# An encoder trunk on eight cores: channel weights in tiles of 8 KB rows, pool sums in the projection, wider V rows

### Which function is being tuned?

```python
proj = h @ w_in[i]                                   # q, k, v | pool input c | gate logits
attn_b = dilated_attention_branch(q, k, v) @ w_attn_out[i]   # dilations 1, 4, 16
pool_b = multiscale_pool_branch(c, w_pool[i], pool_scale[i]) @ w_pool_out[i]
# centred means of 2, 4, 8, 16 tokens minus c, one width for each group of 128 channels
mixer = (g_a * attn_b + g_b * pool_b) @ w_o[i]
h = layer_norm(DN_ALPHA * h + mixer, ...)
ffn = gated_conv_ffn(h, w_up[i], conv_w[i], conv_b[i], w_down[i])   # 1024 -> 2*2816 -> 1024
ple = (p[i] @ w_ple[i]) * jax.nn.sigmoid(h @ w_ple_gate[i])
h = layer_norm(DN_ALPHA * h + ffn + ple, ...)
```

### What was edited?

The weights w_up, w_ple_gate and w_down are laid out by the host as tiles [128, 8 x 512], cast piecewise into DRAM in the same layout, and loaded with one contiguous row of up to 8 KB per partition. The window sums move from the mixer into the projection, right behind the matmuls that make c: the adds run on GpSimd in the first layer and on VectorE in the second, the last step on VectorE in both; their result is stored in bf16 (`pgd`), and the mixer loads that in place of c. V is kept with 256 values for each token and head pair, so that a row is 512 bytes, and stored in two halves per block. The first pair of w_up tiles and the first token block of the channel stage are requested in the last mixer block. Some buffers move, among them the sine table of the second layer; three more projection weights of the second layer are requested before the channel stage ends. No casts are issued in attention any more, two instead of three in each channel block of the first layer, and others at other places.

```diff
-    ("w_o", 1024, 1024), ("w_up", 1024, 2 * DFF), ("w_down", DFF, 1024), ("w_ple", 256, 1024),
-    ("w_ple_gate", 1024, 1024),
+    ("w_o", 1024, 1024), ("w_ple", 256, 1024),
 ]
+TILED = {"w_up": 12, "w_ple_gate": 2, "w_down": 6}
+
+
+def _tiles(n, w):
+
+    out = np.zeros((TILED[n], 128, KC, 512), np.float32)
+    if n == "w_up":
+        for t in range(12):
+            c0 = 512 * (t // 2) + (DFF if t % 2 == 0 else 0)
+            wid = min(512, DFF - 512 * (t // 2))
+            tile = w[:, c0:c0 + wid].reshape(KC, 128, wid).transpose(1, 0, 2)
+            out[t].reshape(128, KC * 512)[:, 0:KC * wid] = tile.reshape(128, KC * wid)
+    elif n == "w_ple_gate":
+        for t in range(2):
+            out[t] = w[:, 512 * t:512 * t + 512].reshape(KC, 128, 512).transpose(1, 0, 2)
+    else:
+        for t in range(6):
+            half, piece = divmod(t, 3)
+            cnt = min(8, NFF - 8 * piece)
+            out[t, :, 0:cnt] = w[1024 * piece:1024 * piece + 128 * cnt, 512 * half:512 * half + 512].reshape(cnt, 128, 512).transpose(1, 0, 2)
+    return out.reshape(TILED[n], 128, KC * 512)
...
-        cd = nc.dram_tensor("cd", [512, S], F32, kind="Internal").ap()
+        pgd = nc.dram_tensor("pgd", [512, S], BF16, kind="Internal").ap()
...
-        vd = nc.dram_tensor("vd", [S, 6, 192], BF16, kind="Internal").ap()
+        vd = nc.dram_tensor("vd", [S, 6, 256], BF16, kind="Internal").ap()
...
+        def plan_tiles(lst, n, l_):
+            for t in range(TILED[n]):
+                for c0 in range(0, tlen(n, t), 2048):
+                    c1 = min(tlen(n, t), c0 + 2048)
+                    lst.append((wt[n][l_, t, :, c0:c1], wtf[n][l_, t, :, c0:c1], ("wb", n, l_, t, c0)))
...
-        wr = [at("wr%d" % s, o_, [128, KC, 512], BF16, lambda s=s: ("wr", s)) for s, o_ in enumerate((2560, 10752, 18944, 27136, 35328, 65024))]
+        wr = [at("wr%d" % s, o_, [128, KC, 512], BF16, lambda s=s: ("wr", s)) for s, o_ in enumerate((97792, 105984, 148992, 22624, 30816, 39008))]
...
-        sinb = at("sinb", 204992, [128, 2, TB], F32, lambda s: ("sinb", s), (2,))
+        sinbs = [at("sinb%d" % i, o_, [128, 2, TB], F32, lambda s, i=i: ("sinb%d" % i, s), (2,)) for i, o_ in enumerate((207616, 143456))]
...
-                    srcv = bass.AP(tensor=srcv.tensor, offset=srcv.offset, ap=[(1152 * d, 128), (1152 * step, cnt), (1, 192)])
+                    srcv = bass.AP(tensor=srcv.tensor, offset=srcv.offset, ap=[(1536 * d, 128), (1536 * step, cnt), (1, 256)])
...
+            weng = "pool" if l == 0 else "dve"
+
+            def window(b, gi):
+
+                w = 2 << gi
+                ck, pk = ("cext", gi), ("pgst", gi)
+                nout = 520 if b == NB - 1 else 512
+                last_ = 528
+                if b == NB - 1:
+                    last_ = 536
+                    sc.op(weng, lambda e: e.memset(cext[:, gi, 528:536], 0.0), writes=[ck])
+                src, skey = cext[:, gi, :], ck
+                dsts = [(sA, "sA"), (sB, "sB")]
+                step_, n, di = 1, last_, 0
+                while step_ < w:
+                    n2 = n - step_
+                    dt_, dk_ = dsts[di % 2]
+                    di += 1
+                    sc.op(weng, lambda e: e.tensor_tensor(out=dt_[:, 0:n2], in0=src[:, 0:n2], in1=src[:, step_:step_ + n2], op=ALU.add),
+                          reads=[skey], writes=[dk_])
+                    src, skey, n, step_ = dt_[:, :], dk_, n2, step_ * 2
+                st = 8 - w // 2
+                sc.op("dve", lambda e: e.scalar_tensor_tensor(out=pgst[:, gi, 0:nout], in0=src[:, st:st + nout], scalar=1.0 / w,
+                                                              in1=cext[:, gi, 8:8 + nout], op0=ALU.mult, op1=ALU.subtract),
+                      reads=[skey, ck], writes=[pk])
...
+                sc.dma("pool", mask_bd, mask_d, writes=[("wb", "mask")])
...
-                for i in range(2, 7):
+                for i in range(4, 7):
...
-                    sc.op("act", lambda e: e.activation(out=cst[:, gi, :], in_=bk[:], func=AF.Copy), reads=[bkey], writes=[(ck_, gi // 2)])
+                    ck = ("cext", gi)
+                    if b == 0:
+                        sc.op("act", lambda e: e.activation(out=cext[:, gi, 0:16], in_=bk[:, 0:16], func=AF.Copy, scale=0.0), reads=[bkey], writes=[ck])
+                    else:
+                        sc.op("act", lambda e: e.activation(out=cext[:, gi, 0:16], in_=cext[:, gi, 512:528], func=AF.Copy), reads=[ck], writes=[ck])
+                    sc.op("act", lambda e: e.activation(out=cext[:, gi, 16:528], in_=bk[:], func=AF.Copy), reads=[bkey], writes=[ck])
+                    window(b, gi)
                     step()
...
+                if b < NB - 1:
+                    sc.dma("sp", pgd.rearrange("(t p) s -> p t s", p=128)[:, :, lo:hi], pgst[:, :, o_:o_ + hi - lo],
+                           reads=[("pgst", gi) for gi in range(4)], writes=[("pgd", b)])
...
+                    if c % 2:
+                        sc.dma("sp", vd.rearrange("(c p) u n -> p c (u n)", p=128)[:, 4 * b + c - 1:4 * b + c + 1, :],
+                               vst[:, c - 1:c + 1].rearrange("p c u n -> p c (u n)"), reads=[("vst", c - 1), ("vst", c)], writes=[("vd", b, c // 2)])
...
+            def load_pg(b):
+                sc.dma("sp", pg[:], pgd.rearrange("(t p) s -> p t s", p=128)[:, :, b * TB:(b + 1) * TB],
+                       reads=[("pgd", q) for q in range(b, min(b + 2, NB))], writes=[("pg", gi) for gi in range(4)])
...
-            for gi in range(4):
-                when(90 + gi, lambda gi=gi: window(0, gi))
...
-                if ui % 12 == 8:
-                    issue_cast(early_casts if l == 0 else late_casts, 1, [])
...
+            def wload(wname, t, width=512):
+                s_ = nring[0] % 6
+                nring[0] += 1
+                n_ = tlen(wname, t)
+                sc.dma("sp", wr[s_][:, 0:n_ // width, 0:width], wt[wname][l, t, :, 0:n_].rearrange("p (k n) -> p k n", n=width),
+                       reads=tkeys(wname, l, t), writes=[("wr", s_)])
+                return s_
...
-                        for gi in {1: (0, 1), 2: (2,), 3: (3,)}.get(oc, ()):
-                            window(b + 1, gi)
-                        if oc == 4 and b + 2 < NB:
-                            load_c(b + 2)
...
-                            issue_cast(early_casts, 2, [])
+                            issue_cast(early_casts if early_casts else late_casts, 2, [], 0 if early_casts else n_late - n_late_mid)
                     elif oc in (2, 5):
-                        issue_cast(late_casts, 2, [])
+                        issue_cast(late_casts, 3, [])
+                    if b == NB - 1 and oc == 1:
+                        first[0] = (wload("w_up", 0, 512), wload("w_up", 1, 512))
+                    if b == NB - 1 and oc == 4:
+                        load_block(0)
                 if nxt:
                     mix()
+                    if b + 2 < NB:
+                        load_pg(b + 2)
...
-            load_block(0)
-            first = {}
-            for i in (0, 4):
...
-                    if l == 0 and i % 7 == 3:
+                    if l == 0 and i in (3, 14):
...
-                        load_wq(l + 1, 1)
+                        for i in range(1, 4):
+                            load_wq(l + 1, i)
```

More of the change, by code:

```diff
@@ L178, in build_program @@
         wb = {n: nc.dram_tensor(n + "_b", [L, k, c], BF16, kind="Internal").ap() for (n, k, c) in WEIGHTS}
+        wtf = {n: din(n, [L, t, 128, KC * 512]) for n, t in TILED.items()}
+        wt = {n: nc.dram_tensor(n + "_t", [L, t, 128, KC * 512], BF16, kind="Internal").ap() for n, t in TILED.items()}
         cosd = din("cosT", [128, S])
@@ L254, in plan, with tlen, tkeys @@
             lst.extend(ps)
+        def tlen(n, t):
+            if n == "w_up":
+                return KC * min(512, DFF - 512 * (t // 2))
+            return 512 * min(8, NFF - 8 * (t % 3)) if n == "w_down" else KC * 512
+        def tkeys(n, l_, t):
+            ks_ = [("wb", n, l_, t, c0) for c0 in range(0, tlen(n, t), 2048)]
+            assert all(q in sc.lastw for q in ks_), (n, l_, t)
+            return ks_
+        def plan_tiles(lst, n, l_):
[3 more added lines that the diff above has]
+                    lst.append((wt[n][l_, t, :, c0:c1], wtf[n][l_, t, :, c0:c1], ("wb", n, l_, t, c0)))
         plan(early_casts, "w_in", 0, 3840, 4352)
@@ L258, in build_program @@
         plan(early_casts, "w_o", 0, 0, 1024)
[L259 to L262, removed]
+        plan_tiles(early_casts, "w_up", 0)
         plan(early_casts, "w_ple", 0, 0, 1024)
-        plan(early_casts, "w_ple_gate", 0, 0, 1024)
-        plan(early_casts, "w_down", 0, 0, 1024)
+        plan_tiles(early_casts, "w_ple_gate", 0)
+        plan_tiles(early_casts, "w_down", 0)
         for c0_ in (0, 384, 768, 1152, 1536, 1920, 2304, 2816, 3840, 4352):
@@ L270, in build_program @@
         n_late_mid = len(late_casts)
```

(170 more changed lines are left out.)

92 lines of the change are left out of this document (24 added, 68 removed).

### What did one profiled run look like?

The page is one execution under the profiler, slowest core; times in us unless marked ns, Lnnn a source line. Parts: engine busy times, 40 slices in busy tenths (PEclk is TensorE's granted clock), DMA queues, the critical chain, the costliest instruction groups (busy, mean ns, idle before and its releaser), DMA issues.

```text
span 4778.5 us, 70509 instructions; the slowest of 8 cores (4737.5 to 4778.5 us)
## 1 busy us (share of the span) xinstructions
PE 4147.9 (87%) x20520; PEld 1952.9 (41%) x20520; DVE 2944.1 (62%) x3994; ACT 2308.6 (48%) x3461; POOL 1384.5 (29%) x1224
## 2 busy tenths in 40 slices
PE   4997868898689999989989988788885999999997
PEld 1443333333244444444444443333332544444443
DVE  4772346876547776666753214587764677777766
ACT  3665534444435555554533355244544455555544
POOL 0000005555323333333320000255452333333332
PEclk7998889899789999999999998899997999999999
DMA  8889867532467787877776697544215666666573
GB/s 159 220 202 194 146 136 154 124 98 71 126 183 191 209 223 195 227 190 205 198 205 183 164 208 167 126 98 119 99 48 172 195 206 204 202 206 206 166 220 125
DMA packets 708821, 808.88 MB, mean 169 GB/s; under 512 B 80608, under 2 KB 621408, under 8 KB 705152
## 3 DMA queue, kind: packets, MB, share of 16 engines
q1 hardware_dynamic: 630240, 694.48, 50.7%
q0 software_dynamic: 50128, 67.94, 10.3%
q10 hardware_dynamic: 28080, 41.94, 2.5%
HBM read 702.08 MB, written 228.49 MB: 195 GB/s over the span
## 4 chain that ended last, share of the span: by engine, by line
PE 64%; DMA 12%; SPq 7%; DVE 7%; issue 5%; ACT 3%; POOL 2%; DVEq 0%; ACTq 0%; POOLq 0%
PE bank L152 64%; SPq L152 7%; DMA wr<-w_up_b 4%; DVE hfD L152 2%; DVE varD L152 1%; DMA wr<-w_down_b 1%; DMA KT<-pd 1%; DMA sinb<-sinT 1%; DMA rz<-rzd 1%; DMA zd<-acc 1%; DMA rzd<-zt 1%; DVE sga L152 1%; DMA hfD<-hA 1%; DMA vd<-vst 1%; DMA hBb<-ybD 1%
## 5 line engine op out<-in xcount | busy, mean ns | idle before, releaser
L152 PE MATMUL bank<-hbE,wr 128*128 128x458 bf16 (+3 forms) x7488 | 1517.6, 361 | 187.8 <-DMA wr<-w_up_b 176.6
L152 PEld LDWEIGHTS bank<-hbE,wr 128*128 128x128 bf16 x7488 | 735.0, 99 | 948.4 <-issue 246.9
L152 POOL TENSOR_TENSOR gT<-yg,yv 128x456 bf16<-128x456 f32 (+1 forms) x396 | 456.5, 1153 | 1037.4 <-PE bank L152 749.8
L152 DVE SCALAR_TENSOR_TENSOR yv<-bank,cw_s,yv 128x456 f32<-128x456 f32 (+1 forms) x792 | 545.3, 689 | 228.9 <-ACT yv L152 130.3
L152 PE MATMUL bank<-gT,wr 128*128 128x456 bf16 (+1 forms) x3168 | 634.5, 356 | 6.3 <-DMA wr<-w_down_b 4.8
L152 DVE SCALAR_TENSOR_TENSOR yg<-bank,cw_s,yg 128x456 f32<-128x456 f32 (+1 forms) x792 | 547.3, 691 | 92.6 <-PE bank L152 23.1
L152 PE MATMUL bank<-hbA,wq 128*128 128x512 bf16 x2048 | 460.0, 385 | 52.0 <-DVE m L152 31.3
L152 PEld LDWEIGHTS bank<-gT,wr 128*128 128x128 bf16 x3168 | 309.0, 98 | 309.5 <-issue 13.2
L152 ACT ACTIVATE yv<-bank,cw_s 128x456 f32<-128x456 f32 (+1 forms) x396 | 286.7, 724 | 201.1 <-PE bank L152 197.9
L152 ACT ACTIVATE yg<-yg 128x456 f32<-128x456 f32 (+1 forms) x396 | 230.2, 581 | 302.2 <-DVE yg L152 290.3
L152 PE MATMUL bank<-hbD,wga 128*128 128x512 bf16 x1024 | 271.1, 409 | 68.2 <-POOL hbD L152 50.1
(11 more groups left out here) (129 smaller groups left out, 5242.0 us busy)
## 6 DMA issues: line engine op xcount, KB each, us to landing
wr<-w_up_b SPq DMA_DIRECT2D x180, 1024.0 KB
wr<-w_down_b SPq DMA_DIRECT2D x72, 1024.0 KB
wr<-w_ple_gate_b SPq DMA_DIRECT2D x36, 1024.0 KB
hfD<-hA SPq DMA_DIRECT2D x32, 1024.0 KB
hB<-hfD SPq DMA_DIRECT2D x32, 1024.0 KB
hfE<-hB SPq DMA_DIRECT2D x16, 1824.0 KB
wr<-w_down_b SPq DMA_DIRECT2D x36, 768.0 KB
w_up_b<-w_up POOLq DMA_DIRECT2D x44, 512.0 KB, 14.1
```

The costliest lines, as they stand in the source:

```text
L152: getattr(eng, fn[0])(*fn[1], **fn[2]).then_inc(sem, inc)
```

### What were the times without the change?

| what | value |
| --- | --- |
| time, median of 3 (lowest, highest) | 4753.21 us (4751.44, 4759.47) |
| profiled execution: its time, its span | 4780.08 us, 4778.5 us |
| spans of the cores | 4737.5 to 4778.5 us |
| busy: TensorE, VectorE, ScalarE, GpSimd | 4147.9, 2944.1, 2308.6, 1384.5 us |
| DMA | 808.88 MB in 708821 packets, 169 GB/s |
| chain that ended last | PE 64%, DMA 12%, SP queue 7%, DVE 7%, issue 5% |

### What happened to the run time?

Slower: a run takes 0.99% more time than it did.

| | before | with the change |
| --- | --- | --- |
| time, median of five executions | 4753.21 us | 4812.27 us |
| lowest and highest of those in the ratio | 4751.44, 4759.97 us | 4797.44, 4812.27 us |
| ratio, 95% interval | | 1.0099 [1.0077, 1.0121] |
| span of the profiled core | 4778.5 us | 4810.6 us |
| DMA packets, MB | 708821, 808.88 | 412437, 804.55 |

The kernel became slower by about 1%. The table cuts the profiled core's span at the first TensorE instruction of each stage.

The account below looks back on a forecast made before the run. TensorE, busy 87% of the span, was taken to pace the kernel, leaving about 630 us idle to win. 4753 - 135 - 70 - 25 + 32 = 4555, set at 4570 us for gain returned by other waits; range 4470 to 4690.

Parts of the forecast that it names:

- First projection, +32 us forecast: First layer's projection: GpSimd's ten adds per block make VectorE, already busy with normalization, wait in order; plus 32 us.
- I add 4 us per block: First projection: allowance for VectorE waiting on GpSimd's adds, an estimated 12 us per block; plus 32 us in all.
- a way to slower, 4840 us: First projection VectorE-bound behind GpSimd, plus 13 us in eight blocks; w_up waits stay, mixer waits move to GpSimd; slower 0.07.
- Channel stages, -135 us forecast: Channel stages: w_up waits of 176.6 us mostly go through 8 KB rows and earlier first pair; 40 us kept, minus 135.
- should mostly go: Channel stage starts: TensorE's waits for w_up tiles mostly vanish, with longer rows and the first pair requested during the last mixer block.
- Mixer stages, -70 us forecast: Both mixers: pool sums leave VectorE, some 17 us of a 61 us block; half of TensorE's idle time goes, minus 70 us.
- Transitions, -25 us forecast: Stage transitions: earlier-free sine buffer and 512-byte V rows shorten waits on m (31.3 us) and attention's operands; minus 25 us.
- The second projection, forecast at 0: Second layer's projection: VectorE has room for the window sums, so no change in time, 0 us.

### Why was the prediction wrong?

The forecast was 4570 us: 135 us less in the channel stages, 70 less in the mixers, 25 less at transitions, and 32 more in the first projection. Measured were 4812 us. The main cause is the first projection, which grew by 169 us on the profiled core, from 389 to 558 us, while all the rest shrank by 137 us. The pool sums were put between the steps of the next block's normalization. That made a round trip through three engines, each of which takes its instructions in program order: ScalarE's copy of c, GpSimd's adds, VectorE's subtraction, VectorE's normalization step, ScalarE's output of that step, then ScalarE's next copy. VectorE stood idle for 4.9 to 7.9 us before each subtraction, with the normalization step behind it. The round took 6 to 10 us for each of four groups per block, and a block went from 45.3 to 68.3 us. With the subtraction and the store of its result moved behind the block, each sum in a buffer of its own and all adds kept, the first projection took 446 us and the kernel 0.983 of the time of before, instead of 1.010. In the second layer, where the same sums run at the same place with no normalization beside them, TensorE was busy for 234 of 235 us from the second block on.

**First projection, +32 us forecast, +169 measured.** The step that failed was "I add 4 us per block"; it was 23. The prediction saw that VectorE must wait for GpSimd's adds in its program order, but priced the wait against VectorE's free time. It did not follow what stands behind VectorE: ScalarE's output of the normalization step, and behind that, in ScalarE's order, the next copy of c that starts the next chain. So the waits of the four groups added up instead of overlapping. It also looked for the limit in a busy engine, and there was none: VectorE was busy for 167 of 330 us, less than the 222 us before. With the adds left out the block still took 56.3 us; with them on VectorE 64.3 us. The prediction also named a way to slower, 4840 us: an extra 13 us a block with VectorE bound behind GpSimd, and nothing won in the channel stages and the mixers. It had the place right, the size too small and the other terms wrong, for those stages won 109 us together; that its total is near the measured one is luck.

**Channel stages, -135 us forecast.** The waits for w_up tiles fell by 70 us (176.6 to 106.6), and the two stages by 55.6 and 14.1 us on the profiled core. The waits inside the first layer's stage, past its start, did go: from 59 to 8 us (the sum over the stage less the waits of its first block). The step that failed was that the waits at the stage starts "should mostly go". They stayed, 99 us of 111. The change requests the first pair of tiles earlier, and that pair had only 8 us of the waits, which went. The other 102 us were, before the change as after it, for the third and fourth pairs: they are requested on SP's queue behind stores that wait for the last mixer block's normalization. Longer rows did not help there: from the request of the third pair to its first matmul it took 10.8 us before and 10.4 us after. With these stores on another queue all waits for w_up tiles fell to 23 us, none of them at a stage start, and the kernel to 1.000 of the time of before. Which of the longer rows, the longer cast rows and the fewer casts ended the waits inside the stage was not tried.

**Mixer stages, -70 us forecast.** They shrank by 9 and 31 us on the profiled core. In the first, the second and third block had a mean granted clock there of 0.81 and 0.78, and on one other core 0.80 and 0.78; the remaining six show 0.90 or more in these stretches, and their first mixer shrank by 17 to 30 us. In the four experiments it took 530 to 537 us, 22 to 29 us less than before. The term was mis-sized: half of TensorE's idle time was to go with the sums, and 40 us of the 70 went. VectorE's work fell as forecast (from some 53 to 37 us a block), but TensorE's wait for GpSimd's bf16 copies (`hbD`) is what it was, 49.9 us after 50.1: the sums were not what ended that wait.

**Transitions, -25 us forecast.** The two attention stages shrank by 29 and 9 us; the waits for their operands fell from 29.7 to 23.6 us (K) and from 22.6 to 10.5 us (V). Wider V rows and the casts that left attention were not tried apart. The wait for `m` stayed, 32.2 after 31.3 us. The step that failed is the assumption that the sine table's buffer held it. At the start of the second projection VectorE waited 24.8 us for the cosine table and 3.2 us for the sine table before the change, 19.8 and 4.9 us after it. Both are requested on SP's queue behind weight loads that waited up to 19.2 and 21.0 us for TensorE; the two weights more (not three) that the change requests early stand in the same order there. The sine table's new place is, besides, that of a buffer whose store to DRAM ends just then. The second projection, forecast at 0, grew by 12 us. In its first block TensorE now waits 4.4 us for a copy of c, which waits for a store of the stage before, and 8.7 us for copies of V, which wait for GpSimd to clear their buffer.

### What carries over to other kernels?

When work is put between the steps of another chain, follow the new chain through the order of every engine it touches until it comes back to the first: if the same engine both starts the new work and ends the old step, each round is paid in full, although no engine is busy. Give the intermediate result a buffer of its own and put the consumer behind the other chain's steps. Before requesting something earlier, look which request the waits are for and what stands before it on its queue: one that stands behind a store that waits is as late as the store.

### What was not expected of the hardware?

In the first projection VectorE's float32 instructions with two SBUF inputs took 683 to 694 ns alone. With the subtraction moved behind the block, those beside GpSimd's adds took up to 1.55 us, and the adds of 521 to 527 columns went from 1.06 us to means of 1.28 to 1.46 us; in this stage that showed only once the order no longer kept the two engines apart. The kernel before has it in the mixer: VectorE's add of 128x527 took 1197 ns there, with GpSimd busy for 185 of 325 us, and 706 ns in the second projection after the change, with GpSimd busy for 9 of 235 us. The Trainium skill names such contention in "GPSIMD Engine Reference", section 1, Specifications: the two engines share SBUF interfaces and contend for VectorE instructions with two SBUF inputs. The traces agree with it: in the first mixer of the kernel after, where GpSimd is busy for 272 of 518 us, VectorE's products with one input in PSUM stay at 687 ns, and one with two SBUF inputs (`hfD`, `meanD`) takes 1022 ns on average.

Weight rows eight times as long made the DMA engines' work only a little smaller: the SP queue's packets fell from 630240 to 349152 at about the same bytes (694.48 and 690.16 MB), and their time only from 50.7% to 47.2% of the span. That total holds other changes too, the wider V rows and the bf16 sums. By size, a packet of 1 KB on that queue took 54 ns on average before the change and one of 8 KB 401 ns after it, 7.4 times as long for eight times the bytes (means over the trace's records of the profiled core).

The granted clock was lower where TensorE had more gaps. Its mean over 100 to 430 us, which mixes the levels of 1.2 and 2.4 GHz, was 0.96 before, 0.81 with the waits, and 0.90 where the subtraction was moved. Within the block shown under the result it was 1.00 from 239 to 256 us, where TensorE was busy almost throughout, and 0.52, near the lower level, from 260 to 282 us, where it was busy for 5.4 of 22 us; eight matmuls of V took 1.46 us at 256 us and 2.72 us at 264 us. So a part of the 169 us may be the clock; how much was not measured by itself.
